# Unused matmuls on TensorE at the joint ahead of the attention and behind the first query tiles' group ends

### Which function is being tuned?

```python
s_c = (jnp.einsum('btgjd,bngd->btgjn', qg, kc) * scale - slopes * d_c)      # compressed keys
p_c = masked_softmax(s_c, d_c >= 0)
o_c = jnp.einsum('btgjn,bngd->btgjd', p_c, vc)
imp = jnp.einsum('btgjn,nm->btgm', p_c, overlap_matrix(n_cmp, n_sel))
...
_, sel_idx = lax.top_k(score, n_top)            # 8 of 32 blocks of 64 keys for each query and group
...
s_s = (jnp.einsum('bqgjd,bgqkd->bqgjk', qb, kg) * scale - slopes * d_s)     # selected blocks
s_w = (jnp.einsum('bqgjd,bkgd->bqgjk', qb, kw) * scale - slopes * d_w)      # sliding window of 512
...
o = g[..., 0:1] * o_c + g[..., 1:2] * unblock(o_s) + g[..., 2:3] * unblock(o_w)
x = x + jnp.concatenate([lru_out, nsa_out], axis=-1) @ w_out[l]
```

### What was edited?

`spare` issues plain matmuls of a 128x128 identity against 384 columns of constants, into a bank whose content nobody needs then; nothing reads their results. Two stand ahead of the last norm's matmul, four behind the projection part, eight between the first and the second score pair. In the slot list a slot of three (into the bank of the output projection) follows the scores of each step that has no PV, no output projection waiting and none yet done, if more than two units are ahead of their PV or the next score is held back. The wait for `v_kc` is repeated ahead of the last norm.

```diff
@@ attn_slots
+        if not mine and s_n > 2 and not om_from and not fill and (s_n - pv_n > 2 or held):
+            slots.append(("SP", 3))
         for pv in mine:
             slots.append(("PV", pv))
@@ build
+        def spare(pe, count, bank):
+
+            for _ in range(count):
+                pe.matmul(bank[:, 0:384], ident, cb[:, 0:384], start=True, stop=True)
@@ tensor_program, norms ("NS")
+                    if m == 24:
+                        pe.wait_ge(*v_kc.to(1))
+                        spare(pe, 2, PS[7])
                     pe.matmul(PS[norm_bank(m)], blockones, T1[:, (n % 2) * 512:(n % 2 + 1) * 512], start=True, stop=True)._wait_ge(*a_sq.to(n)).then_inc(p_sq.sem, 1)
@@ tensor_program, between the parts
+            spare(pe, 4, PS[7])
 
             pe.wait_ge(*a_sz.to(16))
@@ tensor_program, scores ("S")
                     if u["idx"] == 1:
+                        spare(pe, 8, PS[7])
                         pe.wait_ge(*v_nm.to(24))
@@ tensor_program, slots
+                elif s[0] == "SP":
+                    spare(pe, s[1], PP)
```

### What did one profiled run look like?

How to read it: one execution, slowest core, us unless ns; L and a number is a source line. 1 busy time by engine, 2 the same in 40 slices (tenths; PEclk the granted TensorE clock), 3 DMA queues, 4 the chain that set the end, 5 groups by cost and what they waited for, 6 DMA issues and landing times.

```text
span 534.7 us, 10117 instructions; the slowest of 8 cores (526.8 to 534.7 us)
## 1 busy us (share of the span) xinstructions
PE 449.1 (84%) x3613; PEld 230.5 (43%) x3613; DVE 266.7 (50%) x586; ACT 389.4 (73%) x505; POOL 231.0 (43%) x206
## 2 busy tenths in 40 slices
PE   1477867878798999999788698798989989899996
PEld 0122423334345447444244354454545545455562
DVE  0467467767762006333442756526566354655334
ACT  2357877777834367999888388587888979788990
POOL 3125544634733689000324426417264543545550
PEclk9996987979969999999789599899999989999999
DMA  6797910210264001032580011121203122212124
GB/s 166 123 284 144 217 53 0 42 39 2 45 113 78 0 2 44 18 70 51 99 198 1 1 50 73 39 80 56 87 20 117 44 80 80 80 42 81 40 80 158
DMA packets 11373, 40.04 MB, mean 75 GB/s; under 512 B 1942, under 2 KB 2326, under 8 KB 10398
## 3 DMA queue, kind: packets, MB, share of 16 engines
q1 hardware_dynamic: 8414, 29.05, 17.4%
q0 software_dynamic: 2912, 10.34, 11.6%
HBM read 39.77 MB, written 8.39 MB: 90 GB/s over the span
## 4 chain that ended last, share of the span: by engine, by line
PE 58%; DVE 17%; ACT 11%; issue 8%; POOL 4%; DMA 2%; DVEq 0%; SPq 0%; ACTq 0%; POOLq 0%
PE ps L637 14%; PE ps L739 9%; PE ps L794 9%; PE ps L758 8%; PE ps L632 7%; PE ps L737 4%; DVE A L997 3%; DVE catT L930 2%; DMA A<-xg 2%; POOL A L1090 2%; DVE small L992 1%; PE ps L598 1%; PE ps L755 1%; ACT A L896 1%; ACT scr L806 1%
## 5 line engine op out<-in xcount | busy, mean ns | idle before, releaser
L896 ACT ACTIVATE A<-ps 128x1024 bf16<-128x1024 f32 (+1 forms) x222 | 213.4, 1031 | 47.7 <-PE ps L739 26.2
L637 PE MATMUL ps<-A 128*128 128x512 bf16 x512 | 123.9, 398 | 16.3 <-DVE A L906 7.0
L758 PEld LDWEIGHTS ps<-vtok,A 128*128 128x128 bf16 x1648 | 72.4, 99 | 58.0 <-issue 28.7
L758 PE MATMUL ps<-vtok,A 128*128 128x65 bf16 x1648 | 78.8, 196 | 11.6 <-DVE A L997 10.0
L637 PEld LDWEIGHTS ps<-A 128*128 128x128 bf16 x512 | 51.2, 101 | 82.3 <-issue 28.6
L739 PE MATMUL ps<-A 128*128 128x512 bf16 x272 | 83.2, 388 | 2.4 <-ACT A L896 1.1
L1109 POOL TENSOR_SCALAR_AFFINE_SELECT A<-A 128x1024 bf16<-128x1024 bf16 x44 | 47.7, 1092 | 73.4 <-ACT A L896 73.4
L990 DVE TENSOR_SCALAR small<-ps 128x8 f32<-128x8 f32 x48 | 7.9, 165 | 84.3 <-PE ps L758 75.0
L737 PE MATMUL ps<-A 68*128 68x512 bf16 x140 | 45.4, 412 | 2.8 <-DVE A L971 1.6
L794 PE MATMUL ps<-A,catT 128*128 128x512 bf16 x128 | 42.8, 402 | 3.1 <-DVE catT L1044 3.1
L939 DVE TENSOR_TENSOR_SCAN catT<-A,catT 128x512 f32<-128x512 f32 x16 | 25.9, 1636 | 34.7 <-POOL catT L1087 34.6
(11 more groups left out here) (105 smaller groups left out, 602.8 us busy)
## 6 DMA issues: line engine op xcount, KB each, us to landing
A<-xg SPq DMA_DIRECT2D x16, 512.0 KB, 10.7
catT<-xn SPq DMA_DIRECT2D x16, 512.0 KB, 3.5
y<-catT SPq DMA_DIRECT2D x16, 512.0 KB, 2.7
A<-w_in POOLq DMA_DIRECT2D x5, 1024.0 KB, 10.6
A<-w_out POOLq DMA_DIRECT2D x1, 2048.0 KB, 20.4
A<-A SPq DMA_DIRECT2D x6, 256.0 KB, 3.9
A<-w1k POOLq DMA_DIRECT2D x1, 1024.0 KB, 11.0
A<-w1v POOLq DMA_DIRECT2D x1, 1024.0 KB, 15.5
```

Source lines behind the costliest of these rows:

```text
L637: mm = pe.matmul(bank, wv[:, kc, off:off + 128], xb[kc][:, tgs(tg)], start=(kc == 0), stop=(kc == 7))
L758: mm = pe.matmul(OB[:, g * 512 + j * 65:g * 512 + (j + 1) * 65], P[:, c0:c0 + 128], vtok_v[:, 0 if u["kind"] == "s" else 1, u["kt"], g, :] ...
L896: act.activation(PT[u["idx"] % N_PT][ks, :], SB[u["idx"] % 2][ks, :], AF.Exp, scale=0.125)._wait_ge(*p_s.to(u["idx"] + 1)).then_inc(a_e.se ...
```

### What were the times without the change?

| | before |
|---|---|
| time, median of 3 runs | 539.36 us (538.14 to 540.28) |
| profiled execution | 536.09 us; span of its slowest core 534.7 us |
| TensorE matmul busy | 449.1 us (84%) |
| ScalarE busy | 389.4 us (73%) |
| VectorE busy | 266.7 us (50%) |
| mean granted TensorE clock, cores 0 to 7 | 0.948, 0.946, 0.945, 0.933, 0.948, 0.945, 0.946, 0.932 |
| chain that ended last | TensorE 58%, VectorE 17%, ScalarE 11%, issue 8%, GpSimd 4% |

### Faster or slower?

Change in run time: -1.0%.

The changed kernel took 533.94 us (median of 8 runs) where the kernel before took 538.69 us beside it (median of 8): a ratio on record of 0.9896, 95% interval 0.9866 to 0.9925, which is 5.6 us less; the two medians themselves lie 4.75 us apart. One of the eight runs of the changed kernel fell into a chip state in which one die's clock is lowered; ratio and interval leave it out. The profiled execution took 531.25 us, its slowest core 529.9 us.

A forecast was written before the change was run, and what follows sets the result against it. Where the change acts, TensorE was taken to wait on others, its clock being what those waits cost. 2.1 us at the attention's start and 1.0 us at the group ends, given as 3.0 us less, made 536.4 us, range 534.2 to 539.3.

The forecast's parts named there:

- the joint: Behind the last projection, where the attention starts: full clock and an earlier first top-k chain, transpose, scores and PV, 2.1 us less.
- the group ends: Second stretch, VectorE busy 1.7 of 2 us: three short PV groups on the path, 0.3 us each, 1.0 us if clock holds.
- passed on to the end: Behind the early stretch: the 3.0 us less reaches the end, since VectorE, ScalarE and TensorE follow in fixed order.
- the clock would hold: Where the attention starts: TensorE busy about 3.1 of 3.9 us, where 74 to 84% held full clock later in the trace.
- the top-k chain start 1.0 us earlier: Start of the attention: first score pairs save 0.43 us each and, with the first PV, start this chain about 1.0 us earlier.
- No cost of the spare matmuls: Added matmuls, 2.2 us where the attention starts and 3.8 us in the slot loop: nearly all fits into TensorE's idle gaps.
- The way to a slower kernel that was named: Clock falls anyway; spare triples cost 0.96 us each at half clock, delaying transposes and PVs: about 541 us, chance of slower 0.07.

### Why was the prediction right in direction and too small?

Forecast were 536.4 us (534.2 to 539.3), 3.0 us less; measured were 533.94 us, a ratio of 0.9896, 5.6 us less, below the range. The terms of the forecast add up to 3.1 us (2.1 at the joint, 1.0 at the group ends); it says 3.0.

**The main cause of the measured gain was not forecast.** The larger part comes behind the stretch that the change touches. PV stands for the small matmuls that add a unit's result, the rest for everything from the mark to the end; the mark is the first PV of a window or selected-block group behind the start of the output projection, some 45 us into the attention. In the rest the cores of one profiled execution took 229.0 us in the mean before and 226.8 us after: 2.2 of the 3.9 us saved within the attention. There TensorE's clock, at half (1.2 GHz) for 9.8 us a core before, is so for 4.7 us after, in a program that is the same from there on.

The changed kernel brings the later waits at other moments, and whether a wait costs the clock hangs on the moment: the same wait of 1.9 us on VectorE, about 29 us behind the mark, made the clock fall on five cores before and on none after, with no spare matmul near it. In six kernels' traces each core's changes of clock lie on an even grid in time, and the place on it at which this wait ended sorts the 48 cores: from 0.06 to 0.57 of an interval none of 21 lost the clock, elsewhere 25 of 27 did. The kernel before had five cores at 0.73 to 0.78, the changed kernel has all eight at 0.21 to 0.52.

Two delays bear this out. With 13 further unused matmuls just behind the mark the whole change took 540.58 us, 6.6 us more for 2 us of work, and its rest 230.3 us. The same delay in the kernel before, without the change, took 537.49 us (ratio 0.9982, 0.9960 to 1.0005), and its rest went down to 227.7 us, delay included. That the shift fell on the good side was luck as far as the forecast goes.

**The step that failed: "passed on to the end".** The prediction let everything behind the early stretch take as long as before and only start earlier. It put a change of the clock losses there at nothing, and they were the part that moved most: 2.2 us of rest, at 0.46 us for each of the 5.1 us less at half clock. With the matmuls at the joint alone (those at the group ends left out) the kernel took 537.19 us; in its profiled execution the rest rose to 231.4 us, more than the 0.7 us gained ahead of it, and over ten executions its mean core gained nothing (532.5 us against 532.3).

**The joint, 2.1 us forecast, was mis-sized.** The joint is where the attention starts, with TensorE waiting for the last query norm. The PV of the third query tile's compressed keys came 1.2 us earlier (32.75 to 31.57 us behind the first score), but part of that is the first threes of spare matmuls: with the matmuls at the joint alone it came 0.75 us earlier, with those behind the group ends alone 0.6 us. That the clock would hold was right on five cores of the whole change; three lost it once behind TensorE's wait for the first top-k mask, which VectorE forms and TensorE transposes, and with the matmuls at the joint alone all eight lost it there or up to 3 us earlier. What was wrong besides is whose time it is. The chain that ended last, in the changed kernel from the last norm on (start, us, what):

```profile
257.23 0.63 ACT T L877
257.86 0.92 ACT A L911
258.93 1.10 POOL A L1120
260.16 0.53 PE ps L770 x8
...
262.09 0.60 DVE A L1012
262.69 0.52 DVE score L1019
...
264.72 0.22 PE ps L782
```

ScalarE's exponential and GpSimd's mask set when the first PV can start, and VectorE the way to the transpose. TensorE holds 0.53 + 0.22 us of it. The prediction had the top-k chain start 1.0 us earlier; the first PV came 0.36 us earlier on every core, and the transpose behind it 0.4 us earlier on this one (8.09 against 8.49 us behind the first score).

**The group ends, 1.0 us forecast, gave 0.5 us** (13.52 to 12.99 us from that third tile's PV to the mark; 13.29 us with these matmuls alone). A group end is where VectorE reads the shared PSUM banks and TensorE's next PV waits for it: on the slowest core of the changed kernel those waits were still 0.82 and 1.12 us long, so VectorE's work sets this stretch, as forecast. The clock still fell once on every core.

**No cost of the spare matmuls showed**, as forecast: at the joint the second score pair came 2.23 us behind the first both times, with eight of them in between. The way to a slower kernel that was named was spare matmuls at half clock in the way of TensorE's other work. The last three of the 38 did run at half clock on each core, and TensorE still idled 0.04 to 0.57 us behind them. What did make it slower is another thing: a delay of 2 us behind the mark took the whole gain away (540.58 us).

The Trainium skill, page "TensorE: Matmul & The Clock Gate", section "What's actually happening", says that the hardware's watch over TensorE's activity runs free and "doesn't reset when your kernel starts", so that the point of change varies. These traces agree: the grid of clock changes lies elsewhere against the program on each core, and a wait of 1.86 to 1.96 us at one place in the program cost the clock on 25 cores and left it on 23.

**What stays open.** Over 30 executions of the kernel before the mean core took 532.3 us (slowest 537.5), and over seven of the changed kernel 528.5 (slowest 531.8): 3.8 us less in the mean core, 5.7 us in the slowest, which is what is timed. Why the cores of the changed kernel end closer together was not tried; with the joint alone the mean core gained nothing (532.5 us) and the slowest 1.7 us. The recorded clocks give a hint: from granted clock and span, the slowest core of the kernel before spent an estimated 77 us at half clock against 64 in the mean core, that of the changed kernel 42 against 41. Nor was it tried to put spare matmuls at the later waits themselves.

### What carries over to other kernels?

Price a stretch of half clock by whether TensorE sets the pace there, not by its length alone: ahead of the mark, where ScalarE, GpSimd and VectorE set the pace, 19 us less of it (23.9 to 4.7 us a core by the granted clock) brought 1.7 us, about 0.09 us for each; behind it, where TensorE is dense, 0.46 us for each. When a change shifts the whole program by a microsecond or two, compare the clock of every core behind it, stretch by stretch, before crediting the change, and try a plain delay of the same size as a control: here a delay of 2 us lengthened the rest by 3.5 us in one kernel (226.8 to 230.3) and shortened it by 1.3 us in the other (229.0 to 227.7). A wait whose fall is followed by dense TensorE work may be the better place for filler than one behind which other engines set the pace; no run here tried it.

### What did the runs show of the hardware that was not expected?

The granted clock of the same program differs from core to core within one execution: behind the mark the changed kernel's core 5 lost none, its core 1 lost it three times and took 7.7 us longer from there to the end (232.2 against 224.5 us). A window of 2 us with 0.14 us of matmuls kept the clock at 1.00 on one core, and one with 0.20 us was followed by half clock on another. Adding 13 useless matmuls to the kernel before left its time as it was, 537.49 against 539.08 us.
